# Eight conv blocks interleaved with the last DeltaNet units, and output weights loaded in parts, in a hybrid decoder layer

### What does this kernel compute?

```python
def hybrid_layer(x, ...):                       # x: (8, 2048, 1024) float32
    h = rmsnorm(x, norm_in_w)
    proj = h @ w_in
    qkv, z_g, b_g, a_g, gate_b, gate_c, h_c, z_c = jnp.split(proj, split_at, axis=-1)
    qkv = jax.nn.silu(causal_depthwise_conv(qkv, conv_qkv_w))     # 4 taps
    ...                                         # 8 heads x 128, l2norm of q and k
    o = gated_delta_rule_chunked(q, k, v, g, beta)
    o = rmsnorm(o, gdn_norm_w) * jax.nn.silu(z_g.reshape(shp))
    y_c = gate_b * (causal_depthwise_conv(gate_c * h_c, conv_w) + conv_b)   # 3 taps, 1024 channels
    y_c = y_c * jax.nn.silu(z_c)
    mix = jnp.concatenate([o, y_c], axis=-1)    # 2048 wide
    return x + mix @ w_out                      # followed by a final rmsnorm
```

### What was edited?

The first eight of the 32 conv blocks get places (`conv_at`) in the merged list of every engine, from 24 after the start of the last unit on, one every 8. The other 24 come behind all units. GpSimd loads the second conv group's weights with the first block. The output weights come in four parts, each with its own place behind the load of a conv group's weights, at blocks 8, 12, 16 and 20. So that the early blocks have memory while the last units run, buffers which the units need no more are laid out first and the conv buffers over them; `mixC` becomes eight tiles. The conv taps of VectorE count on a semaphore of their own. The last unit no longer resets the tails of its conv inputs. The matmuls of conv and output are the same in number and shape.

```diff
-T_CONV = NU * T + 100.0
-T_OUT = T_CONV + 128 * 2.0 + 10.0
+NFILL = 8
+T_FILL = NU * T + 4.0
+T_CONV = NU * T + 92.0
+T_OUT = T_CONV + (32 - NFILL) * 8.0 + 10.0
+def conv_at(m):
+
+    return T_FILL + 8.0 * m if m < NFILL else T_CONV + 8.0 * (m - NFILL)
...
-            at = T_CONV + 2.0 * (4 * m + i)
-            uses.append((at, at + 8.0, ("c%d" % i, m)))
+            at = conv_at(m) + 2.0 * i
+            uses.append((at, at + (3.4 if m < NFILL else 8.0), ("c%d" % i, m)))
...
+    xp = {s: sbd("xp" + s, [128, 515], F32R) for s in "kqv"}
+    dg = {s: sbd("dg" + s, [128, 4, 128], F32R) for s in "kqv"}
+    Grow = [sbd(f"Grow{i}", [128, 512]) for i in range(2)]
+    Dm = [sbd(f"Dm{i}", [128, 512]) for i in range(2)]
+    Xf = sbd("Xf", [128, 4, 128], F32R)
+    vT = sbd("vT", [128, 512], F32R)
+    Ec = sbd("Ec", [128, 512])
...
     esG.close()
-    mixC = sb("mixC", [128, 8, L], BF16)
+    esD.close()
...
+    mixC = [sb(f"mixC{i}", [128, L], BF16) for i in range(8)]
     wo = sb("wo", [128, 16, D], BF16)
...
-            play(*[f(n) for n in range(NU) for f in (heads, weights, gram, parts, decayed)])
-
-            pool.wait_ge(mix_ok, NU)
-            for q4 in range(4):
+            def wo_load(q4):
+
+                yield conv_at(8 + 4 * q4) + 0.5
+                if q4 == 0:
+                    pool.wait_ge(mix_ok, NU)
                 pool.dma_start(out=wo[:, q4 * 4:(q4 + 1) * 4, :],
                                in_=wout_d.rearrange("(g p) n -> p g n", p=128)[:, q4 * 4:(q4 + 1) * 4, :]).then_inc(
                     wo_in[q4], 16)
...
+            def conv(m):
+                c, tb = divmod(m, 4)
+                a = m % 2
+                if tb == 0:
+                    yield conv_at(m) + 0.4
+                    if m == 0:
+                        wait_full(pool, ("Cv", NU - 1))
+                    else:
+                        pool.wait_ge(acc3_ok, m)
+                    pool.memset(xp3[:, 0:2], 0.0).then_inc(xp30_ok, 1)
+                    if c + 1 < 8:
+                        for quarter in range(4):
+                            load_w(NH + c + 1, quarter)
+                yield conv_at(m) + 7.9
+                wait_read(pool, ("c2", m))
+                pool.wait_ge(acc3_ok, m + 1)
+                own.up(pool.tensor_tensor(out=acc3[a][:], in0=Bsb[a][:], in1=acc3[a][:], op=ALU.mult))
+                yield conv_at(m) + 8.7
+                wait_read(pool, ("c3", m))
+                own.wait(pool)
+                pool.tensor_tensor(out=mixC[c][:, blk(tb)], in0=acc3[a][:], in1=szc[a][:], op=ALU.mult).then_inc(mixc_ok, 1)
+
+            play(*[wo_load(q4) for q4 in range(4)], *[f(n) for n in range(NU) for f in (heads, weights, gram, parts, decayed)],
+                 *[conv(m) for m in range(32)])
...
-            play(decays(), *[f(n) for n in range(NU) for f in (project, gram, invert, scan, norms)])
...
+            def conv_block(m):
+                c, tb = divmod(m, 4)
+                g = NH + c
+                for i4, col in enumerate((128, 256, 0, 384)):
+                    key = ("c%d" % i4, m)
+                    for ch in range(8):
+                        yield conv_at(m) + 2.0 * i4 + 0.25 * ch
+                        if ch == 0:
+                            if tb == 0 and i4 == 0:
+                                pe.wait_ge(w_in[g % 2], 64 * (g // 2 + 1))
+                            wait_free(pe, key)
+                        i = pe.matmul(bank(key)[:, :], lhsT=wbuf[g % 2][:, ch, col:col + 128], rhs=hT[:, ch, blk(tb)],
+                                      start=(ch == 0), stop=(ch == 7))
+                    filled(key, i)
+
+            play(decays(), *[f(n) for n in range(NU) for f in (project, gram, invert, scan, norms)],
+                 *[conv_block(m) for m in range(32)])
```

More of the change, by code:

```diff
@@ L146, in build_nc @@
     esG = ExitStack()
+    esD = ExitStack()
     def sb(name, shape, dt=F32):
@@ L155, in sbg, with sbd @@
         return esG.enter_context(nc.sbuf_tensor("s_" + name, list(shape), dt))
+    def sbd(name, shape, dt=F32):
+        return esD.enter_context(nc.sbuf_tensor("s_" + name, list(shape), dt))
     def sem(name):
@@ L201, in build_nc @@
     Q1, Q1T, Q2, Q2T, Q4T = (sbg(n, [128, 4, 128], F32R) for n in ("Q1", "Q1T", "Q2", "Q2T", "Q4T"))
-    xp = {s: sbg("xp" + s, [128, 515], F32R) for s in "kqv"}
-    dg = {s: sbg("dg" + s, [128, 4, 128], F32R) for s in "kqv"}
-    vT = sbg("vT", [128, 512], F32R)
     zs = sbg("zs", [128, 4, 512], BF16)
@@ L212, in build_nc @@
     egl = sbg("egl", [128, 8, NT])
-    Grow = [sbg(f"Grow{i}", [128, 512]) for i in range(2)]
     td = sbg("td", [128, 512])
-    Dm = [sbg(f"Dm{i}", [128, 512]) for i in range(2)]
-    Ec = sbg("Ec", [128, 512])
     qc = [sbg(f"qc{i}", [128, 512], F32R) for i in range(3)]
@@ L221, in build_nc @@
     sk = sbg("sk", [128, NT])
-    Xf = sbg("Xf", [128, 4, 128], F32R)
     Xb = [sbg(f"Xb{i}", [32, 16, 16]) for i in range(2)]
@@ L281, in build_nc @@
                          "o2_ok", "q2_ok", "rn_ok", "mix_ok"))
-    xp30_ok, acc3_ok, mixc_ok, sq3_ok, ms3_ok, rs3_ok, y_ok = (
-        sem(n) for n in ("xp30_ok", "acc3_ok", "mixc_ok", "sq3_ok", "ms3_ok", "rs3_ok", "y_ok"))
+    xp30_ok, conv_ok, acc3_ok, mixc_ok, sq3_ok, ms3_ok, rs3_ok, y_ok = (
+        sem(n) for n in ("xp30_ok", "conv_ok", "acc3_ok", "mixc_ok", "sq3_ok", "ms3_ok", "rs3_ok", "y_ok"))
     own_act, own_dve, own_pool = sem("own_act"), sem("own_dve"), sem("own_pool")
@@ L442, in heads @@
                     yield T * n + CONV[s] + 2.4
+                    if n == NU - 1:
+                        continue
                     wait_full(pool, ("C" + s, n))
@@ L445, in heads @@
                         pool.memset(xp[s][:, 0:3].bitcast(F32), 0.0).then_inc(tail_ok, 1)
-                        if n + 1 < NU:
-                            taps(n // 4 + 1, s)
+                        taps(n // 4 + 1, s)
                     else:
@@ L747, in _ @@
                             pe.wait_ge(wo_in[g // 4], 16)
-                        i = pe.matmul(bank(key)[:, :], lhsT=(mixT if g < 8 else mixC)[:, g % 8, tok(t)], rhs=wo[:, g, half * 512:(half + 1) * 512],
+                        i = pe.matmul(bank(key)[:, :], lhsT=mixT[:, g, tok(t)] if g < 8 else mixC[g - 8][:, tok(t)], rhs=wo[:, g, half * 512:(half + 1) * 512],
                                       start=(g == 0), stop=(g == 15))
@@ L906, in squares, with conv @@
                 act.activation(out=q2[:], in_=kq[:, 2 + n % 4, :].bitcast(F32), func=AF.Square, scale=(128.0 * EPS) ** 0.5).then_inc(q2_ok, 1)
[L908 to L916, removed]
+            def conv(m):
+                a = m % 2
+                for key, at, dst, func in ((("c0", m), 2.2, Csb, AF.Copy), (("c2", m), 6.2, Bsb, AF.Copy), (("c3", m), 8.2, szc, AF.Silu)):
+                    yield conv_at(m) + at
+                    if m == 0:
+                        wait_read(act, ("G1", NU - 1))
                     wait_full(act, key)
-                    if n >= 2:
-                        act.wait_ge(mixc_ok, n - 1)
+                    if m >= 2:
+                        act.wait_ge(mixc_ok, m - 1)
                     if func == AF.Copy:
@@ L923, in _ @@
                         taken(key, act.activation(out=dst[a][:], in_=bank(key)[:, :], func=func))
+            play(*[window(n) for n in range(-1, NU)], *[f(n) for n in range(NU) for f in (project, invert, scan, squares, roots)],
+                 *[conv(m) for m in range(32)])
             for t in range(NT):
@@ L1106, in scan, with conv @@
                 dve.tensor_tensor(out=mixT[:, hd, blk(r)], in0=og[:], in1=td[:], op=ALU.mult).then_inc(mix_ok, 1)
[L1108 to L1113, removed]
+            def conv(m):
+                c, tb = divmod(m, 4)
+                a = m % 2
+                key = ("c1", m)
+                yield conv_at(m) + 4.4
                 wait_full(dve, key)
-                wait_read(dve, ("c0", n))
+                wait_read(dve, ("c0", m))
                 if tb == 0:
@@ L1118, in _ @@
                 else:
-                    dve.wait_ge(acc3_ok, n)
+                    dve.wait_ge(acc3_ok, m)
                 taken(key, dve.tensor_tensor(out=xp3[:, 2:514], in0=bank(key)[:, :], in1=Csb[a][:], op=ALU.mult))
+                yield conv_at(m) + 5.2
                 wait_read(dve, key)
[L1122 to L1125, removed]
-                for j in (1, 0):
[L1127 to L1130, removed]
+                if m >= 2:
+                    dve.wait_ge(mixc_ok, m - 1)
+                taps_done = Count(conv_ok)
+                taps_done.n = 3 * m
+                taps_done.up(dve.tensor_scalar(out=acc3[a][:], in0=xp3[:, 2:514], scalar1=cw[:, 16 + c:17 + c], scalar2=cb[:, c:c + 1],
+                                               op0=ALU.mult, op1=ALU.add))
+                for j in (1, 0):
+                    yield conv_at(m) + 6.6 - 0.7 * j
+                    taps_done.wait(dve)
```

(5 more changed lines are left out.)

### What does the profiler show before the change?

How to read it: one execution, slowest core, us unless ns; L and a number is a source line. 1 busy time by engine, 2 the same in 40 slices (tenths; PEclk the granted TensorE clock), 3 DMA queues, 4 the chain that set the end, 5 groups by cost and what they waited for, 6 DMA issues and landing times.

```text
span 1106.1 us, 22764 instructions; the slowest of 8 cores (1096.4 to 1106.1 us)
## 1 busy us (share of the span) xinstructions
PE 973.9 (88%) x5445; PEld 630.9 (57%) x5445; DVE 561.2 (51%) x1414; ACT 584.7 (53%) x1122; POOL 584.1 (53%) x1437
## 2 busy tenths in 40 slices
PE   1376899899999999999998999879499999999997
PEld 0243677676766767767776676764144444444443
DVE  2533465655656556566565665534134444533333
ACT  4645567777677776777767768532022222222222
POOL 1205777777777877777876877604144444330000
PEclk9998899999999999999999999659699999999999
DMA  9602222222222222222222222008802222104443
GB/s 207 181 23 46 55 45 50 48 49 57 45 50 48 51 56 47 48 47 51 55 48 44 50 51 46 21 2 167 137 14 42 35 43 36 25 1 139 152 153 109
DMA packets 86493, 71.21 MB, mean 64 GB/s; under 512 B 39232, under 2 KB 72800, under 8 KB 86368
## 3 DMA queue, kind: packets, MB, share of 16 engines
q1 hardware_dynamic: 65808, 48.75, 16.2%
q0 software_dynamic: 20560, 21.01, 13.3%
HBM read 71.80 MB, written 18.94 MB: 82 GB/s over the span
## 4 chain that ended last, share of the span: by engine, by line
PE 61%; issue 10%; DVE 9%; DMA 8%; ACT 6%; POOL 3%; SPq 2%; DVEq 0%; ACTq 0%; POOLq 0%
PE p_pb L733 18%; PE p_pb L748 10%; PE p_pb L646 9%; PE p_pb L580 8%; PE p_pb L593 5%; DMA s_wbuf<-wsg 3%; PE p_pb L606 3%; DVE s_td L1055 3%; DVE s_Xf L1011 2%; PE p_pb L618 2%; ACT s_kq L822 1%; DMA scr_x<-s_Xf 1%; SPq L356 1%; DMA s_Xb<-scr_x 1%; PE p_pb L701 1%
## 5 line engine op out<-in xcount | busy, mean ns | idle before, releaser
L733 PE MATMUL p_pb<-s_hT,s_wbuf 128*128 128x512 bf16 x1024 | 225.9, 384 | 16.0 <-DMA s_wbuf<-wsg 16.0
L580 PE MATMUL p_pb<-s_hT,s_wbuf 128*128 128x512 bf16 x768 | 225.1, 391 | 0.6 <-DVE s_AQ L1034 0.6
L481 POOL TENSOR_TENSOR s_tw<-s_Xb,s_UVb 32x15 f32<-32x15 f32 (+7 forms) x480 | 144.5, 301 | 81.9 <-DMA s_Xb<-scr_x 28.2
L484 POOL TENSOR_TENSOR s_UVb<-s_UVb,s_tw 32x15 f32<-32x15 f32 (+7 forms) x480 | 149.5, 311 | 70.0 <-POOL s_tw L481 1.7
L733 PEld LDWEIGHTS p_pb<-s_hT,s_wbuf 128*128 128x128 bf16 x1024 | 101.1, 99 | 140.7 <-issue 22.9
L525 POOL TENSOR_TENSOR s_acc<-s_Bsb,s_acc 128x512 f32<-128x512 f32 x32 | 40.5, 1264 | 132.0 <-DVE s_xp L1131 132.0
L580 PEld LDWEIGHTS p_pb<-s_hT,s_wbuf 128*128 128x128 bf16 x768 | 63.0, 99 | 48.3 <-issue 9.7
L1120 DVE TENSOR_TENSOR s_xp<-p_pb,s_Csb 128x512 f32<-128x512 f32 x32 | 22.1, 692 | 125.6 <-PE p_pb L733 88.7
L1067 DVE TENSOR_TENSOR s_UV<-s_UVc,s_diagm 128x512 fp32r<-128x512 f32 x64 | 43.5, 720 | 66.4 <-DMA s_UVc<-scr_uv 65.9
L1082 DVE TENSOR_TENSOR s_W<-s_W,p_pb 128x512 fp32r<-128x512 f32 x64 | 43.9, 686 | 52.8 <-PE p_pb L646 52.2
L606 PE MATMUL p_pb<-s_hT,s_wbuf 128*128 128x512 bf16 x256 | 70.4, 384 | 0.0
(11 more groups left out here) (160 smaller groups left out, 2269.4 us busy)
## 6 DMA issues: line engine op xcount, KB each, us to landing
s_wbuf<-wsg POOLq DMA_DIRECT2D x64, 256.0 KB, 4.8
s_xt<-x SPq DMA_DIRECT2D x16, 512.0 KB, 8.9
s_Grow<-scr_g SPq DMA_DIRECT2D x32, 256.0 KB, 3.4
scr_x<-s_Xf SPq DMA_DIRECT2D x32, 256.0 KB, 2.3
s_xr<-x SPq DMA_DIRECT2D x16, 512.0 KB, 4.8
y<-s_yt SPq DMA_DIRECT2D x16, 512.0 KB, 3.7
s_wo<-wout POOLq DMA_DIRECT2D x4, 1024.0 KB, 26.1
scr_uv<-s_UVb SPq DMA_DIRECT2D x32, 64.0 KB, 1.7
```

The lines of the kernel that those rows point to most:

```text
L481: own.up(pool.tensor_tensor(out=tw[:, 0:i, i:16], in0=x[:, 0:i, i:i + 1].to_broadcast([32, i, 16 - i]), in1=u[:, i:i + 1, i:16].to_broadca ...
L484: own.up(pool.tensor_tensor(out=u[:, 0:i, i:16], in0=u[:, 0:i, i:16], in1=tw[:, 0:i, i:16], op=ALU.subtract))
L580: i = pe.matmul(bank(key)[:, :], lhsT=w[:, c, col[s]:col[s] + 128], rhs=hT[:, c, blk(tb)], start=(c == 0), stop=(c == 7))
L733: i = pe.matmul(bank(key)[:, :], lhsT=wbuf[n % 2][:, ch, col:col + 128], rhs=hT[:, ch, blk(tb)], start=(ch == 0), stop=(ch == 7))
```

### How long did it take before?

| | us |
|---|---|
| median of 3 runs | 1114.22 (1111.05 to 1115.5) |
| profiled execution | 1107.84 |
| its span, slowest core (core 1) | 1106.1 |
| spans of the 8 cores | 1096.4 to 1106.1 |
| PE busy | 973.9 (88%) |
| DVE, ACT, POOL busy | 561.2, 584.7, 584.1 |

### Did it help?

New time over old: 0.9561, so faster.

The changed kernel takes 1064.46 us (median, 1062.27 to 1068.59) against 1113.58 us before (1111.05 to 1115.5): a ratio of 0.9561, 95% interval 0.9538 to 0.9584, 49 us less. The forecast was 1076 us with a range of 1065 to 1090. The direction was right; the gain is 11 us larger than forecast, and the time lies just outside the range. In some executions the cores of one die show a lower granted clock and take some per cent longer (one with the loads moved alone took 1181.93 us at 0.86, where the others took 1091 to 1095), and every ratio here leaves them out.

A forecast was written before the change was run, and what follows sets the result against it. TensorE bounds the kernel. Fill to 781 us plus 24 blocks of 165 us end at 946 us instead of 984, saving 38 us (44 without gaps): 1076 us, 8 in 10 between 1065 and 1090.

The forecast's parts named there:

- The units' end has room for conv blocks: From 700 to about 746 us the last units run alone at clock 0.55, then 0.50: about 20 us at full clock.
- Eight blocks and the units' rest take 81 us: After 700 us, eight blocks (55 us) among 20 us of work end at 775 us without a gap, 781 at share 0.93.
- The share of 0.93: TensorE's busy share in the units' stages, 18.6 of 20 us until about 700 us, applied to the fill.
- Before, the last block ends at 984 us: Conv stage before: 28 blocks from 791.7 us end at 984 us; after the change the last 24 end at 946 us.
- Output weights loaded behind the conv groups' weights remove the whole wait: The fifth conv block's 16.0 us wait for the second weight group goes, as all needed weights land early.
- Other engines have room: VectorE, ScalarE and GpSimd are busy at most 15.7 of 20 us; conv adds about 9 to 10 at full rate.
- Slower, 1145 us: In the fill, scan handoffs wait behind conv and half clock makes 75 us take 150, ending 31 us later; slower: chance 0.03.

### Why the direction was right and the forecast gain too small

The main cause of the 49 us: the 46.1 us in which the last units ran alone (the units' end) held only 16.4 us of TensorE work at full clock, and eight conv blocks now run in the rest (the fill). That is 29.7 us on core 1, which is followed here; a further 15.9 us are a wait for weights that is gone, and 5.1 us are conv matmuls that ran at the lower clock behind that wait and at the stage's start. With the loads moved alone the kernel took 1092.86 us (against 1111.35 beside it, a ratio of 0.9829), so the loads give about 18.5 us and the fill, added to them, about 30.

The forecast was a gain of 38 us, 1076 us in all. It failed at the length of the fill, which it had 9.3 us too long, and by 3.0 us at a lower clock behind the wait of before, which it left out.

**The units' end has room for conv blocks, as its work is small at full clock.** Right. The last units' end had TensorE busy 38.16 of 46.1 us at a granted clock of 0.52. With the fill, 71.22 of 71.7 us are busy at 1.00. Seen by busy share alone, 8 us were free; yet 22 us of matmuls with unused results, put there on top of the moved loads, cost nothing (ratio 0.9831 against 0.9829). The low clock hid the room, but it did not make the stretch long: with those matmuls and the clock at 0.93 the eight cores took 68.3 us in the mean from one and the same event (22 us ahead of the stretch) to the first conv matmul, against 68.6 us without them. The length came mostly from handoffs between the engines. The Trainium skill, TensorE: Matmul & The Clock Gate, section "What's actually happening", says that the clock is throttled by default and activity releases the throttle, with two states, 1.2 and 2.4 GHz. The traces agree: 0.50 with the units' matmuls alone, 1.00 with conv matmuls between them.

**Eight blocks and the units' rest take 81 us: 75 us of work at a busy share of 0.93.** This is the step that failed. It took 71.7 us, 9.3 less, for two reasons. The share of 0.93 was read from a stretch in which units run without conv blocks (18.6 of 20 us busy) and TensorE's gaps are waits for ScalarE and VectorE. Conv blocks need only `hT`, weights and a free bank, and had 0.5 us of gaps in 71.7 (0.99 busy), so more than 5 us of forecast gaps were not there. And the units' work was taken as 20 us, busy time multiplied by the clock; it was 16.4 us. Busy time at half clock also holds parts that don't scale: the scan matmul that updates the state took 0.31 us at full clock and 0.45 us at half. Whether that is all of the 3.6 us is not shown.

**Before, the last block ends at 984 us, 28 blocks after 791.7 us.** Too early by 4.1 us, and so the gain too small by as much: they ended at 988.1. The 28 blocks took 196.4 us where full clock gives 193.4. After 15.9 us without a matmul the clock was at a half (0.50 from 791.7 to 795 us, 1.00 from 798), so this wait cost its own length and 3 us behind it. The forecast priced the wait alone; the other 1.1 us are its 0.215 us a matmul where 0.216 were measured, and rounding. The Trainium skill, TensorE: Matmul & The Clock Gate, section "Wait — 56ns, not 53.3ns?", has 215.7 ns from start to start for back-to-back matmuls of 512 columns at 2.4 GHz; the trace's 110.52 us for 512 agree.

Together: 38 us forecast, 9.3 from the fill and 4.1 from the end of the blocks before, less 0.8 for 24 blocks that took 165.8 instead of 165 us: 50.6 us on this core, 49 us timed.

**Output weights loaded behind the conv groups' weights remove the whole wait.** Right: no idle time before a conv matmul is left, and the loads alone gave 18.5 us, the 16 us of the wait and most of the 3 us behind it.

**Other engines have room, and nothing but the output weights and the output stage needs the last unit early.** Right: in the fill VectorE, ScalarE and GpSimd were busy 39.6, 40.8 and 36.8 of 71.7 us. The last unit ended 26 us later than before relative to a common event (96.6 us behind it, 70.9 before), at no cost that shows: the 24 conv blocks behind the fill ran at full clock without a gap.

**Slower, 1145 us, if handoffs stall behind conv blocks and the clock stays at half.** It didn't happen: 0.5 us idle, clock 1.00.

The two parts do not add up freely: a fill without the moved loads can lose. With four blocks in the fill and the loads in the old order the kernel took 1123.33 us, 1% more than before: the four blocks that used to hide all but 16 us of the loads had been spent, and TensorE waited 46.4 us. Eight blocks with the old order were not run. With the loads moved the same four blocks gave 1075.59 us (0.9674), and eight 1064.46 us (0.9561): each of the last four blocks still found 3 us of room.

### What carries over to other kernels?

Price the room in a stretch in which a chain of handoffs runs alone as its length less its work at full clock, not as its idle time: here 29.7 us against 8. Busy time multiplied by the granted clock overstated that work here (20 us forecast, 16.4 measured). Work that waits for no other engine filled the stretch with hardly a gap (0.5 of 71.7 us), so the discount read from a stage that has handoffs was wrong for it. Before pulling work forward, look at what it hides where it is now: here four blocks hid some 21 of 37 us of loads, and moved forward without a change to the loads they made the kernel 1% slower.

### What did the runs show of the hardware?

A long TensorE wait cost more than its length: after 15.9 us idle the next 28 blocks took 3.0 us more than at full clock. A scan tile of four handoffs took 2.30 to 2.33 us at half clock and 2.02 us at full, so doubling the clock shortened it by 13% only. Over the units' end the clock was 0.53 with the loads moved alone, 0.93 with 102 added matmuls of unused results (core 1), and 0.72, 0.86 and 0.88 on three cores with 42. Counted from a common event some 22 us earlier, the same stretch took 68.6, 68.3 and 67.2 us in the mean of all eight cores.
